# Swish by Silu, down-projection eviction by ScalarE without its bias, and two of twelve low weight halves by GpSimd

## The edit

- The glu branch: before, VectorE adds the bias, takes the minimum with the limit, ScalarE takes the sigmoid, and VectorE multiplies the two. After, VectorE adds the bias, ScalarE applies Silu with scale alpha in place, and the minimum moves into the last operation (as a minimum with the swish of the limit). The product is then alpha times too large, which the eviction of the down projection divides out.
- The lin branch: `dispatch` writes b_lin + 1 to memory once, so that the bounds are shifted and "+ 1" falls away.
- The down projection: its bias is not loaded, broadcast and added for each group. ScalarE evicts it with a Copy scaled by 1/alpha (VectorE does that for a small second block alone). The gated sum of down biases is made in `combine` by a matmul of a dense gate (tokens x 32 experts, made by GpSimd in `dispatch`) with b_down, and VectorE adds it to the residual from PSUM, tile by tile.
- The low parts of halves 5 and 8 of each turn are made by GpSimd, in its program between the gather and the broadcasts.
- TensorE: the second block's matmuls come first, and the code of the first block is shared by all kinds of group. The transposes of a next group's rows come in pairs at halves 8 and 10.

```diff
+    POOL_HALVES = (5, 8)
+    SWISH_MAX = ALPHA * LIMIT / (1.0 + math.exp(-ALPHA * LIMIT))
...
+                def split(n, s, first):
+                    pool.wait_ge(w_hi, (0 if first else halves_before(s)) + n + 1)
+                    if not first or n >= SLOTS:
+                        pool.wait_ge(half_done, (0 if first else halves_before(s)) + n - SLOTS + 1)
+                    nc.gpsimd.tensor_tensor(wl[:, n % SLOTS], raw[:, raw_slot(n, first)], wh[:, n % SLOTS].bitcast(F32), ALU.subtract
+                                            ).then_inc(w_lo_pool, 1)
...
                 with pool.Fori(1, count) as s:
                     pool.wait_ge(turned, 8 * s)
                     gather(s + 1)
-                    pool.wait_ge(y_stored, 32 * s)
-                    pool.sem_inc(y_free, 1)
-                    spread_down(s - 1)
+                    for n in POOL_HALVES:
+                        split(n, s, False)
                     spread_up(s + 1)
                     store(s - 1)
...
             @block.scalar
+                def swish_glu(s, c, nb):
+                    g = swish[:, 0:nb, c * 512:c * 512 + 512]
+                    act.wait_ge(glu_joined, 4 * s + 2 * c + 2)
+                    nc.scalar.activation(g, g, ACT.Silu, scale=ALPHA).then_inc(swished, 1)
+                def take_down(s, c, bank, nb, small, done):
+                    act.wait_ge(y_stored, 32 * (s + 1))
+                    act.wait_ge(half_done, done)
+                    blocks = slice(0, 1 if small else nb)
+                    nc.scalar.activation(y[:, blocks, c * 512:c * 512 + 512], ps_u[bank][:, blocks], ACT.Copy, scale=1.0 / ALPHA).then_inc(y_act, 1)
...
             @block.vector
                 def split(n, s, first):
+                    if by_pool(n, first):
+                        return
...
-                    take(glu, c, bias_g, bank, nb, small, unit_taken, 2 * units)
-                    dve.wait_ge(unit_taken, 2 * (units + 1))
-                    v.tensor_scalar(g, g, LIMIT, None, ALU.min).then_inc(clipped, 1)
-                def swish(s, c, nb):
-                    g = glu[:, 0:nb, c * 512:c * 512 + 512]
-                    dve.wait_ge(sig_done, 2 * s + c + 1)
-                    v.tensor_tensor(g, g, sig[:, 0:nb], ALU.mult).then_inc(swished, 1)
+                    join(swish, slice(c * 512, c * 512 + 512), c, bias_g, bank, nb, small, glu_joined, 4 * s + 2 * c)
...
-                    v.scalar_tensor_tensor(out=hid[:, 0:nb, c * 512:c * 512 + 512], in0=lin[:, 0:nb], scalar=1.0,
-                                           in1=glu[:, 0:nb, c * 512:c * 512 + 512], op0=ALU.add, op1=ALU.mult).then_inc(hid_done, 1)
+                    v.scalar_tensor_tensor(out=hid[:, 0:nb, c * 512:c * 512 + 512], in0=swish[:, 0:nb, c * 512:c * 512 + 512], scalar=SWISH_MAX,
+                                           in1=lin[:, 0:nb], op0=ALU.min, op1=ALU.mult).then_inc(hid_done, 1)
...
             @block.tensor
+                def half(second, stat_hi, stat_lo, slot, k_half, bank):
+                    with pe.If(second == 0):
+                        pe.sem_inc(one_block, 1)
+                    with pe.Else():
+                        with pe.If(second == 1):
+                            block_half(stat_hi, stat_lo, slot, k_half, bank, 1, True)
+                        with pe.Else():
+                            block_half(stat_hi, stat_lo, slot, k_half, bank, 1, False)
+                    block_half(stat_hi, stat_lo, slot, k_half, bank, 0, False).then_inc(half_done, 1)
...
 def combine(...):
             @block.vector
                 for t in range(TILES):
                     b = t % BUFS
                     dve.wait_ge(h_loaded[b], 16 * (t // BUFS + 1))
+                    dve.wait_ge(biased, t + 1)
+                    nc.vector.tensor_tensor(ht[:, b], ht[:, b], ps_b[t % 2][:], ALU.add).then_inc(bias_taken, 1)
+                    dve.wait_ge(bias_taken, t + 1)
...
+            @block.tensor
+            def _(pe):
+                for i in (0, 1):
+                    for t in range(TILES // 2):
+                        last = nc.tensor.transpose(ps_gt[i][0:EXPERTS, t * P:(t + 1) * P], dense_gate[:, i * (TILES // 2) + t, :], ident[:])
+                    last.then_inc(gates_turned, 1)
...
+                        last = nc.tensor.matmul(ps_b[t % 2][:, c * 512:(c + 1) * 512], gT[:, t * P:(t + 1) * P], b_d[:, c * 512:(c + 1) * 512], start=True, stop=True)
```

More of the change, by code:

```diff
@@ L18 @@
+import math
 from contextlib import ExitStack
@@ L1180, in in_turn, with by_pool, wait_lo, unit_bank @@
             return n + TURN - UP if first else n
+        def by_pool(n, first):
+            return in_turn(n, first) % TURN in POOL_HALVES
+        def wait_lo(eng, n, s, first):
+            m = in_turn(n, first)
+            pool_done = m // TURN * 2 + sum(m % TURN >= h for h in POOL_HALVES)
+            if by_pool(n, first):
+                eng.wait_ge(w_lo_pool, pool_done if first else 2 * s + pool_done)
+            else:
+                eng.wait_ge(w_lo, m - pool_done + 1 - (TURN - UP) if first else 10 * s - (TURN - UP) + m - pool_done + 1)
         def raw_slot(n, first):
-            return (in_turn(n, first) + 2) % RAW
+            return n % RAW if first else (n + 2) % RAW
         def loads_to(n, s, first):
             return n // RAW + 1 if first else 2 * s - 1 + (n + 8) // RAW
[L1189 to L1195, removed]
+        def unit_bank(unit, first):
+            return unit % BANKS if first else (unit - 2) % BANKS
         def groups_of(eng):
@@ L1288, in store @@
                         send(1)
[L1290 to L1300, removed]
                 gather(0)
+                split(POOL_HALVES[0] - TURN + UP, 0, True)
                 spread_up(0)
-                for t in (glu, lin, y):
+                for t in (swish, lin, y):
                     nc.gpsimd.memset(t[:, 1, :], 0.0).then_inc(zeroed, 1)
@@ L1372, in turn, with evacuate @@
                     if not first:
-                        second_last, last_expert = second_at(act, s - 1), expert_at(act, s - 1)
-                    P0 = 4 if first else 8 * s
-                    for i in range(UP if first else TURN):
[L1376 to L1380, removed]
+                        second_last = second_at(act, s - 1)
+                    base, P0 = (0, 4) if first else (halves_before(s), 8 * s)
+                    def evacuate(i):
+                        if i in (3, 5):
+                            c = i // 2 - 1
+                            for_blocks(act, second, lambda nb: swish_glu(s, c, nb))
+                        if i in (10, 12) and not first:
+                            c = i // 2 - 5
+                            for_kinds(act, second_last, lambda nb, small: take_down(s - 1, c, unit_bank(4 + c, first), nb, small, base + i))
+                    for i in range(UP if first else TURN):
                         if not first:
@@ L1385, in turn @@
                                 pieces2(P0 + i - 2, hTh, second_last, i - 4)
[L1386 to L1389, removed]
+                            if i == 8:
+                                for q in (0, 1):
+                                    piece(P0 + 4 + q, xTh, 0, q)
+                            if i == 10:
+                                for q in (0, 1):
+                                    pieces2(P0 + 6 + q, xTh, second_next, q)
                         split(i + LEAD, s, first)
+                        evacuate(i)
                         if i == 9:
-                            act.wait_ge(hid_done, 2 * s + 2)
+                            act.wait_ge(lin_joined, 4 * s + 4)
                             load_up_bias(s + 1)
@@ L1421, in _ @@
                 split(LEAD, count, False)
+                for c in (0, 1):
+                    for_kinds(act, last, lambda nb, small: take_down(count - 1, c, unit_bank(c, False), nb, small, halves_before(count) + 2 * c + 2))
                 act.wait_ge(up_bias_loaded, 32 * (count + 1))
-                act.wait_ge(down_bias_loaded, 16 * count)
                 act.sem_inc(act_ended, 1)
@@ L1473, in take_glu @@
+                        v.tensor_tensor(to[0:SMALL, 1, cols], ps_u[bank][SMALL:2 * SMALL, 1], to[0:SMALL, 1, cols], ALU.add).then_inc(joined, 1)
+                    else:
+                        v.tensor_tensor(to[:, 0:nb, cols], ps_u[bank][:, 0:nb], bias[:, columns].unsqueeze(1).to_broadcast([P, nb, 512]), ALU.add).then_inc(joined, 2)
+                def take_glu(s, c, bank, nb, small, done, first):
                     dve.wait_ge(half_done, done)
-                    if not isinstance(s, int):
+                    if not first:
@@ new lines, in take_down @@
+                def take_down(s, c, bank, small, done):
+                    if small:
+                        part = y[0:SMALL, 1, c * 512:c * 512 + 512]
+                        dve.wait_ge(y_stored, 32 * (s + 1))
+                        dve.wait_ge(half_done, done)
```

(107 more changed lines are left out.)

124 lines of the change are left out of this document (67 added, 57 removed).

## The program it belongs to

```python
def expert_block(args):
    xblk, e = args
    glu = jnp.minimum(xblk @ w_glu[e] + b_glu[e], SWIGLU_LIMIT)
    lin = jnp.clip(xblk @ w_lin[e] + b_lin[e], -SWIGLU_LIMIT, SWIGLU_LIMIT)
    hid = glu * jax.nn.sigmoid(SWIGLU_ALPHA * glu) * (lin + 1.0)
    return hid @ w_down[e] + b_down[e]

y = lax.map(expert_block, (xb, block_expert)).reshape(P, D)
return jnp.zeros_like(h).at[tok_buf].add(y * w_buf[:, None].astype(h.dtype))
...
h = h + moe(hn, ...)
return rmsnorm(h, final_g)
```

## Where the time went without the edit

| | |
|---|---|
| time before, median of three runs | 2299.52 us (2288.21 to 2304.75) |
| the profiled execution's own time | 2252.43 us |
| its span, from the first to the last instruction | 2250.7 us |
| TensorE busy (matmuls) | 1980.0 us, 88% |
| VectorE busy | 1704.7 us, 76% |
| ScalarE busy | 1041.3 us, 46% |
| GpSimd busy | 593.2 us, 26% |
| HBM read, written | 473.10 MB, 36.78 MB |

### One profiled run, no edit

How to read it: one execution, slowest core, us unless ns; L and a number is a source line. 1 busy time by engine, 2 the same in 40 slices (tenths; PEclk the granted TensorE clock), 3 DMA queues, 4 the chain that set the end, 5 groups by cost and what they waited for, 6 DMA issues and landing times. The chain is left out here.

```text
span 2250.7 us, 33817 instructions
## 1 busy us (share of the span) xinstructions
PE 1980.0 (88%) x9760; PEld 1628.5 (72%) x9761; DVE 1704.7 (76%) x1759; ACT 1041.3 (46%) x1038; POOL 593.2 (26%) x383
## 2 busy tenths in 40 slices
PE   5999778799489999889999899989999999999940
PEld 4898657687367877668777678867887788778730
DVE  4111247663569999999999888999898898988837
ACT  4111225432145566655565555664465555554401
POOL 0000003100423234343433522343142232432200
PEclk9999877899589999999999999999999999999965
DMA  4110002032478889997988977997699787987447
GB/s 145 47 45 19 1 3 76 29 113 104 144 251 286 294 308 331 341 345 262 336 286 322 348 265 229 342 339 274 241 323 318 249 288 281 320 278 245 156 192 303
DMA packets 249756, 510.67 MB, mean 227 GB/s; under 512 B 22771, under 2 KB 31491, under 8 KB 247653
## 3 DMA queue, kind: packets, MB, share of 16 engines
q1 hardware_dynamic: 233712, 456.40, 58.9%
q0 software_dynamic: 14640, 48.93, 5.4%
q10 hardware_dynamic: 1348, 4.60, 0.5%
HBM read 473.10 MB, written 36.78 MB: 227 GB/s over the span
## 5 line engine op out<-in xcount | busy, mean ns | idle before, releaser
L1437 DVE TENSOR_TENSOR w_lo<-w_raw,w_hi 128x2048 fp32r<-128x2048 f32 x384 | 895.1, 2343 | 108.2 <-ACT w_hi L1338 74.1
L1338 ACT ACTIVATE w_hi<-w_raw 128x2048 fp32r<-128x2048 f32 x384 | 728.4, 1912 | 369.5 <-PE unit_ps L1593 203.9
L1595 PE MATMUL unit_ps<-w_hi,xT_hi 128*128 128x512 f32 x1024 | 416.3, 407 | 44.3 <-DVE xT_hi L1453 22.1
L1597 PE MATMUL unit_ps<-w_hi,xT_lo 128*128 128x512 f32 x1024 | 405.0, 396 | 0.0
L1596 PE MATMUL unit_ps<-w_lo,xT_hi 128*128 128x512 f32 x1024 | 404.5, 395 | 0.0
L1294 POOL PARTITION_BROADCAST glu_bias<-glu_bias x33 | 91.0, 2758 | 809.0 <-DMA lin_bias<-in_b_lin 802.8
L1595 PEld LDWEIGHTS unit_ps<-w_hi,xT_hi 128*128 128x128 f32 x1024 | 195.3, 191 | 98.1 <-issue 60.8
L1597 PEld LDWEIGHTS unit_ps<-w_hi,xT_lo 128*128 128x128 f32 x1024 | 195.3, 191 | 42.5
L1596 PEld LDWEIGHTS unit_ps<-w_lo,xT_hi 128*128 128x128 f32 x1024 | 196.0, 191 | 37.5
L1595 PE MATMUL unit_ps<-w_hi,hidT_hi 128*128 128x512 f32 x512 | 209.2, 409 | 13.1 <-DVE w_lo L1437 11.6
L1597 PE MATMUL unit_ps<-w_hi,hidT_lo 128*128 128x512 f32 x512 | 201.3, 393 | 0.0
(11 more groups left out here) (291 smaller groups left out, 3329.5 us busy)
## 6 DMA issues: line engine op xcount, KB each, us to landing
w_raw<-in_w_glu SPq DMA_DIRECT2D x128, 1024.0 KB, 5.3
w_raw<-in_w_lin SPq DMA_DIRECT2D x128, 1024.0 KB, 5.2
w_raw<-in_w_down SPq DMA_DIRECT2D x128, 1024.0 KB, 6.7
y_again<-y_rows SPq DMA_DIRECT2D x16, 1024.0 KB, 15.7
w_in_raw<-in_w_in SPq DMA_DIRECT2D x12, 512.0 KB, 4.6
va<-in_x SPq DMA_DIRECT2D x8, 512.0 KB, 4.5
w_out_raw<-in_w_out SPq DMA_DIRECT2D x8, 512.0 KB, 3.4
x_again<-in_x SPq DMA_DIRECT2D x8, 512.0 KB, 5.1
```

Source lines behind the costliest of these rows:

```text
L1338: nc.scalar.activation(wh[:, n % SLOTS], raw[:, raw_slot(n, first)], ACT.Copy).then_inc(w_hi, 1)
L1437: v.tensor_tensor(wl[:, n % SLOTS], raw[:, raw_slot(n, first)], wh[:, n % SLOTS].bitcast(F32), ALU.subtract).then_inc(w_lo, 1)
L1595: nc.tensor.matmul(out, stat_hi[:, j, k, :], wh[:, slot, kk, :], start=(k == 0), stop=False)
L1597: last = nc.tensor.matmul(out, stat_lo[:, j, k, :], wh[:, slot, kk, :], start=False, stop=(k == KT - 1))
```

## Expected

The prediction took TensorE to bound most of the experts' stage. From 2299.5 us it took 25 us of idle time won, added 10 for the combine and 5 for late halves: about 2290 us, range 2240 to 2350 us.

## Measured

Change in run time: +13.1%.

The kernel after takes 2579.4 us (median; 2569.46 to 2579.83), against 2302.14 us before. The ratio on record is 1.131 with an interval of 1.1242 to 1.1377; the two medians stand at 1.120 to 1. The prediction said 2290 us, in 2240 to 2350.

The account below looks back on a forecast made before the run.

Parts of the forecast that it names:

- TensorE bounds the stage, and only its idle time can be won, about half of it, 25 us: Experts' stage: TensorE busy 98.78 of 100 us; no matmul removed, so about half its idle time, 25 us, is won.
- the 44.3 us ahead of the up-projection matmuls: Experts' stage: TensorE's idle time before up-projection matmuls, nearly all released by VectorE; about 25 us expected back.
- The full transfers that were to keep half of it: Experts' stage: idle time beyond the 25 us won was expected to remain where the weights' transfers are full.
- The bias pass in the combine costs 10 us, as VectorE runs there without a pause: Combine: a further VectorE pass of 1024 columns costs about 1.3 us in each of eight tiles, 10 us in all.
- A subtraction on GpSimd takes 5 us: Experts' stage: GpSimd's subtraction of 2048 columns, estimated from its 2.43 us broadcast of 1024 columns; twice VectorE's time.
- It makes half 5 late by one or two us in one-block groups, 5 us in all: One-block groups: GpSimd's subtraction stands behind scatter and gather, so half 5 may arrive late, adding about 5 us.
- The way to the other side: GpSimd and VectorE hold each other up, 2358 us: Experts' stage: some 64 subtractions each stall TensorE about 1 us, giving about 2358 us; slower by over 1% had 0.30.

## Looking back

### Why the prediction was wrong

The forecast was 2290 us, and the kernel took 2579.4 us, against 2302.14 us before. In the profiles the experts' stage grew by 263.9 us and the combine by 9.3 us.

**The main cause: GpSimd is made to change its code twice in every turn, and comes late to the weight halves that TensorE needs.** Its subtraction and its bias broadcast belong to different sets of code: a turn that has both has the records of a change ahead of each, and a loop that lacks one of the two has none. In the trace after, each change is a pair of MODIFY_POOL_CONFIG records and then a stretch in which nothing runs on GpSimd: 5.9 us ahead of the broadcasts and 7.6 us ahead of the subtraction in the turn that was read, 5.5 to 9.9 us in all turns. The broadcasts, the scatter and the gather stand between the two, one behind another, so both delays reach half 5. TensorE waited 284.4 us for GpSimd's halves, 8.9 us a turn on the mean of 32. With all low halves back on VectorE, and nothing else undone, the kernel took 2218.58 us and the experts' stage 1496.0 us instead of 1827.7. With GpSimd still making both halves but the broadcasts left out, so that no code changed in the loop, TensorE waited 11.6 us and the stage took 1534.8 us. With copies in their place, again without a change of code, the stage took 1626.2 us: 201.5 us less although the step had grown from 4.5 to 9.1 us on the mean.

Point by point:

- *TensorE bounds the stage, and only its idle time can be won, about half of it, 25 us.* The mechanism was right in the main, the size wrong. With all low halves on VectorE the rest of the change took 67.8 us off the stage (1563.8 to 1496.0 us). I read only the 44.3 us ahead of the up-projection matmuls and left out the transposes and the down projection: TensorE's waits for VectorE were 68.3 us in all, and 12.1 us were left. The full transfers that were to keep half of it did not. Idle time wasn't all, either: TensorE's busy time in the stage fell by 17.8 us (1474.0 to 1456.2), with no fewer matmuls, at a mean granted clock of 0.99 instead of 0.98.
- *The bias pass in the combine costs 10 us, as VectorE runs there without a pause.* The cost was right: 1.21 us a tile, and the combine took 88.4 us instead of 79.1. The reason was not quite: VectorE pauses for 1.54 us a tile, waiting for ScalarE, but the pass stands outside that pause.
- *A subtraction on GpSimd takes 5 us.* Right: 4.73 us on the mean. The Trainium skill (GPSIMD Engine Reference, 4.1 Engine selection) has GpSimd about two times slower than VectorE with two inputs; the trace agrees, 4.73 against 2.45 us.
- *It makes half 5 late by one or two us in one-block groups, 5 us in all.* This is the step that failed. The forecast counted the work of scatter, gather and subtraction, and took GpSimd's order for free of gaps. In the turn that was read, the subtraction could have begun at 1339.8 us and began at 1347.5; TensorE stood for 10.25 us. Over the stage the waits came to 284.4 us, where 5 were forecast. The sign was in the trace before: 6.2 us of idle "issue" between the MODIFY_POOL_CONFIG records and the first broadcast, once in that kernel, as nothing in its loop has such records.
- *The clock was in no term of the sum.* After that wait of 10.25 us TensorE ran the next 7.51 us at a mean granted clock of 0.62, partly at the lower level of 1.2 GHz, and then at 1.00 again (2.4 GHz). Over the stage the same 6697 matmuls kept it busy for 52.2 us longer than with all low halves on VectorE (1508.4 against 1456.2 us), at a mean clock of 0.91 instead of 0.99. Waits and clock together are 336.6 us, against 331.7 us by which the stage is longer with the halves on GpSimd.
- *The way to the other side: GpSimd and VectorE hold each other up, 2358 us.* The direction was right, the cause was not. Blocking is there: the 12 of VectorE's 320 subtractions that overlapped one of GpSimd's took 4.74 us on the mean, the other 308 took 2.36, and the mean of all rose from 2.34 to 2.45 us. The Trainium skill (SBUF — State Buffer, Who interferes with whom) has a VectorE operation with two SBUF inputs contend with a GpSimd operation that reads SBUF, and these rows agree. But TensorE waited only 1.9 us for VectorE's low halves, and the kernel without broadcasts, where GpSimd is on time, bounds the blocking, with the subtraction's length, at 38.8 us of the stage.

Two things shape the cost. Off the path it is small: with all halves on VectorE and one tiny operation per turn that forces the same changes, GpSimd stood for 9.9 us a turn and the stage grew by 34.8 us, 28.5 of them in TensorE's waits for later gathers. And the loading does not run ahead: with halves 8 and 11 on GpSimd instead of 5 and 8, the change began at 1405.4 us, just behind the high part's end at 1405.18 us, though GpSimd had been free, and so in 21 of 32 turns. TensorE still waited 123.9 us for the halves and 57.4 us, instead of 10.2, for gathered rows; the stage took 1711.2 us, only 116.5 less than in the kernel after.

What stays open: how much of the 292.9 us between the kernel after and the one without broadcasts belongs to the broadcasts' own 4.5 us a turn. By the kernel with copies, whose step was longer, it is at most 91.4 us (1626.2 - 1534.8), and the changes of code have at least 201.5. Open too is which part of the rest of the change (product, eviction, or TensorE's shared code) brought which part of the 67.8 us, and why one change of code takes 5.5 us and another 9.9. None of these was run apart.

### What to carry to other kernels

Before an operation is moved to GpSimd, look at what else its loop runs: two operations of different sets of code cost a change each way, here 5.5 to 9.9 us each, and no row of the operation's own duration shows it. Sum the whole order of the engine up to the deadline, with its idle "issue" gaps, and look for MODIFY_POOL_CONFIG records. And price a wait of TensorE of some 10 us at more than its length, since it came back at the lower clock here: 52.2 us of slower matmuls on top of 284.4 us of waits.

### What the runs showed of the hardware

- GpSimd's change of code shows as paired MODIFY_POOL_CONFIG records and an idle stretch: in the kernel after 5.5 to 9.8 us ahead of broadcasts and 7.5 to 9.9 us ahead of subtractions, and 9.9 us a turn ahead of an operation of 185 ns. Small copies, scatters and gathers ran on either side of it with no such records of their own.
- The change starts only when the engine's program comes to it, behind the wait that stands ahead of it (1405.4 us, 0.2 us after the high part that was waited for; the same 0.2 us in 21 of 32 turns of that kernel).
- A copy of 128x1024 on GpSimd took 1.04 to 1.06 us in the kernel with copies where it overlapped no subtraction of VectorE's. The 84 of 128 copies that took over 2 us, up to 3.4, all overlapped one: an engine with much room on the page can be late all the same.
